# Merge stage of a diffusion block: first product in plain fp32, weights split for the second product alone, epsilon inside the square root

### What is the reference?

```python
def rmsnorm(x, g):
    xf = x.astype(jnp.float32)
    y = xf * lax.rsqrt(jnp.mean(xf * xf, axis=-1, keepdims=True) + RMS_EPS)
    return (y * g.astype(jnp.float32)).astype(x.dtype)

def merge_branches(y_na, y_hy, gate_logits, w_o_na, w_o_hy, w_out):
    g_na, g_hy = jnp.split(jax.nn.sigmoid(gate_logits), N_BRANCHES, axis=-1)
    return (g_na * (y_na @ w_o_na) + g_hy * (y_hy @ w_o_hy)) @ w_out
...
        x = x + g_mix * rmsnorm(merge_branches(y_na, y_hy, gl, *out_params), norm_mix_post[layer])
        h = modulate(rmsnorm(x, norm_ffn_pre[layer]), sh_ffn, sc_ffn)
        x = x + g_ffn * rmsnorm(conv_ffn(h, *ffn_params), norm_ffn_post[layer])
```

### What does the change do?

The first product uses plain fp32 matmuls, one in place of three, on unsplit weights and unsplit branch outputs; its weights come into a buffer of four chunks of their own (two chunks are there from before, as they were). Only the second product's weights and the feed-forward weights pass through the ring, and the order of the loads is new. GpSimd splits the ring's chunks after VectorE has set its small column tables. Epsilon is the bias of ScalarE's square root, which now reads the mean square from PSUM. The stages behind count the ring's chunks from 8 in place of 16.

```diff
--- before.py
+++ after.py
@@ -1913,12 +1913,12 @@
 
     d, vec, mod, corec = core.d, core.vec, core.mod, core.corec
     BANKS = 6
-    N_W = 2 * KD
+    RAW = 4
     with ExitStack() as ctx:
         sb, ps, sem, sems = scope(nc, ctx, "merge")
         ring = core.ring
         S, mm_done = ring.slots, ring.used
-        in_hi, in_lo = sb("in_hi", [P, KD, LOCAL], F32R), sb("in_lo", [P, KD, LOCAL], F32R)
+        w_raw, eps = sb("w_raw", [P, RAW, KD, P]), sb("eps", [P, 1])
         mix_hi, mix_lo = sb("mix_hi", [P, KD, LOCAL], F32R), sb("mix_lo", [P, KD, LOCAL], F32R)
         gated, mixed = sb("gated", [P, 2, 2, LOCAL]), sb("mixed", [P, 2, LOCAL])
         branch = core.branch
@@ -1932,13 +1932,14 @@
 
         BY_VECTOR = KD - 3
         PAIRS, pair_done, sq_x1 = KD // 2, sem("pair_done"), sb("sq_x1", [P, KD, LOCAL])
-        cols, in_split_hi, in_split_lo, gates_on, mixed_done, mix_hi_done, mix_lo_done = (
-            sem(n) for n in ("cols", "in_split_hi", "in_split_lo", "gates_on", "mixed_done", "mix_hi_done", "mix_lo_done"))
-        evac, squared, ms_mm, eps_added, rooted, rs_done, scaled, x1_done = (
-            sem(n) for n in ("evac", "squared", "ms_mm", "eps_added", "rooted", "rs_done", "scaled", "x1_done"))
+        raw_in = [sem(f"raw_in{b}") for b in range(RAW)]
+        cols, first_mm, gates_on, mixed_done, mix_hi_done, mix_lo_done = (
+            sem(n) for n in ("cols", "first_mm", "gates_on", "mixed_done", "mix_hi_done", "mix_lo_done"))
+        evac, squared, ms_mm, eps_set, rooted, rs_done, scaled, x1_done = (
+            sem(n) for n in ("evac", "squared", "ms_mm", "eps_set", "rooted", "rs_done", "scaled", "x1_done"))
         block_ctx = ExitStack()
         block = block_ctx.enter_context(nc.Block())
-        parts = ((core.y_na, 0), (core.y_hy, KH))
+        parts = (core.y_na, core.y_hy)
 
         def residual(engine, ops, chunks, scaled, x1_done):
 
@@ -1954,33 +1955,45 @@
 
         @block.sync
         def _(sp):
-            for c in range(EARLY, N_W):
-                ring.load(sp, c, d["w_merge"][c])
-                if c == EARLY:
-                    sp.dma_start(x1[:, :, :], d["xw"][:, :, ds(REACH_AT + 1, LOCAL)].rearrange("k p t -> p k t")).then_inc(x_in, 16)
-
+            def load_first(c):
+                if c - EARLY >= RAW:
+                    sp.wait_ge(first_mm, c - RAW + 1)
+                sp.dma_start(w_raw[:, (c - EARLY) % RAW, :, :], d["w_merge"][c]).then_inc(raw_in[(c - EARLY) % RAW], 16)
+
+            for c in range(EARLY, EARLY + RAW):
+                load_first(c)
+            for c in range(2):
+                ring.load(sp, c, d["w_merge"][KD + c])
+            sp.dma_start(x1[:, :, :], d["xw"][:, :, ds(REACH_AT + 1, LOCAL)].rearrange("k p t -> p k t")).then_inc(x_in, 16)
+            for c in range(2, S):
+                ring.load(sp, c, d["w_merge"][KD + c])
+            for c in range(EARLY + RAW, KD):
+                load_first(c)
+            for c in range(S, KD):
+                ring.load(sp, c, d["w_merge"][KD + c])
             for c in range(S):
-                ring.load(sp, N_W + c, d["w_up"][c])
+                ring.load(sp, KD + c, d["w_up"][c])
 
         @block.gpsimd
         def _(pool):
-            for c in range(N_W + S - 2):
-                ring.split_lo(pool, c, core.early[:, c, :, :] if c < EARLY else None)
+            pool.memset(eps[:, :], RMS_EPS).then_inc(eps_set, 1)
+            pool.wait_ge(cols, 4)
+            for c in range(KD + S - 2):
+                ring.split_lo(pool, c)
             residual(pool, nc.gpsimd, range(BY_VECTOR, KD), pool_scaled, pool_x1)
 
         @block.tensor
         def _(pe):
             for n in range(KD):
-                pe.wait_ge(ring.ready, n + 1)
+                if n >= EARLY:
+                    pe.wait_ge(raw_in[(n - EARLY) % RAW], 16 * ((n - EARLY) // RAW) + 16)
                 if n >= 3:
                     pe.wait_ge(gates_on, 2 * (n - 2))
+                w = core.early[:, n, :, :] if n < EARLY else w_raw[:, (n - EARLY) % RAW, :, :]
                 for m in range(2):
-                    for k in range(KH * m, KH * m + KH):
-                        if n == 0:
-                            pe.wait_ge(in_split_lo, m + 1)
-                        last = product(nc, acc[:, 2 * (n % 3) + m, 0:LOCAL], ring.hi[:, n % S, k, :], ring.lo[:, n % S, k, :],
-                                       in_hi[:, k, :], in_lo[:, k, :], k == KH * m, k == KH * m + KH - 1)
-                last.then_inc(mm_done, 1)
+                    for k in range(KH):
+                        last = nc.tensor.matmul(acc[:, 2 * (n % 3) + m, 0:LOCAL], w[:, KH * m + k, :], parts[m][:, k, :], start=(k == 0), stop=(k == KH - 1))
+                last.then_inc(first_mm, 1)
             pe.wait_ge(gates_on, 2 * KD)
 
             def mean_square(m, n):
@@ -1988,13 +2001,13 @@
                 nc.tensor.matmul(ms[:, m, 0:LOCAL], core.mean[:, :], sq[:, n % 2, :], start=(n == 0), stop=(n == KD - 1)).then_inc(ms_mm, 1)
 
             for n in range(KD):
-                pe.wait_ge(ring.ready, KD + n + 1)
+                pe.wait_ge(ring.ready, n + 1)
                 if n >= BANKS:
                     pe.wait_ge(evac, n - BANKS + 1)
                 for k in range(KD):
                     if n == 0:
                         pe.wait_ge(mix_lo_done, k + 1)
-                    last = product(nc, acc[:, n % BANKS, 0:LOCAL], ring.hi[:, (KD + n) % S, k, :], ring.lo[:, (KD + n) % S, k, :],
+                    last = product(nc, acc[:, n % BANKS, 0:LOCAL], ring.hi[:, n % S, k, :], ring.lo[:, n % S, k, :],
                                    mix_hi[:, k, :], mix_lo[:, k, :], k == 0, k == KD - 1)
                 last.then_inc(mm_done, 1)
                 if n:
@@ -2006,19 +2019,12 @@
 
         @block.scalar
         def _(act):
-            for m, (y, at) in enumerate(parts):
-                ring.split_hi(act, m, core.early[:, m, :, :])
-                nc.scalar.activation(in_hi[:, at:at + KH, :], y[:, :, :], ACT.Copy).then_inc(in_split_hi, 1)
-            for c in range(EARLY, S):
-                ring.split_hi(act, c)
-
             nc.scalar.activation(table_ahead[:, :], core.mean[:, 0:1], ACT.Sqrt)
             for n in range(KD):
-                act.wait_ge(mm_done, n + 1)
-                if n:
-                    ring.split_hi(act, n + S - 1)
                 act.wait_ge(mixed_done, n + 1)
                 nc.scalar.activation(mix_hi[:, n, :], mixed[:, n % 2, :], ACT.Copy).then_inc(mix_hi_done, 1)
+                if n < S:
+                    ring.split_hi(act, n)
 
             def square(m, n, src):
                 if m == 0 and n >= 2:
@@ -2026,29 +2032,27 @@
                 nc.scalar.activation(sq[:, n % 2, :] if m == 0 else sq_x1[:, n, :], src, ACT.Square).then_inc(squared, 1)
 
             for n in range(KD):
-                act.wait_ge(mm_done, KD + n + 1)
+                act.wait_ge(mm_done, n + 1)
                 if n == 0:
                     act.wait_ge(cols, 4)
                 nc.scalar.activation(branch[:, n, :], acc[:, n % BANKS, 0:LOCAL], ACT.Identity, scale=col[:, 3, n:n + 1]).then_inc(evac, 1)
                 square(0, n, acc[:, n % BANKS, 0:LOCAL])
-                if n:
-                    ring.split_hi(act, n + KD + S - 2)
-            act.wait_ge(eps_added, 1)
-            nc.scalar.activation(rs[:, 0, :], rs[:, 0, :], ACT.Sqrt).then_inc(rooted, 1)
+                if 0 < n < KD - 1:
+                    ring.split_hi(act, n + S - 1)
+            act.wait_ge(eps_set, 1)
+            act.wait_ge(ms_mm, KD)
+            nc.scalar.activation(rs[:, 0, :], ms[:, 0, 0:LOCAL], ACT.Sqrt, bias=eps[:, 0:1]).then_inc(rooted, 1)
             for n in range(KD):
                 if n < BY_VECTOR:
                     act.wait_ge(x1_done, n + 1)
                 else:
                     act.wait_ge(pool_x1, n - BY_VECTOR + 1)
                 square(1, n, x1[:, n, :])
-            act.wait_ge(eps_added, 2)
-            nc.scalar.activation(rs[:, 1, :], rs[:, 1, :], ACT.Sqrt).then_inc(rooted, 1)
+            act.wait_ge(ms_mm, KD + PAIRS)
+            nc.scalar.activation(rs[:, 1, :], ms[:, 1, 0:LOCAL], ACT.Sqrt, bias=eps[:, 0:1]).then_inc(rooted, 1)
 
         @block.vector
         def _(dve):
-            for m, (y, at) in enumerate(parts):
-                dve.wait_ge(in_split_hi, m + 1)
-                nc.vector.tensor_tensor(in_lo[:, at:at + KH, :], y[:, :, :], in_hi[:, at:at + KH, :].bitcast(F32), ALU.subtract).then_inc(in_split_lo, 1)
             nc.vector.tensor_scalar(col[:, 2, :], mod[:, SC_FFN:SC_FFN + KD, 0], 1.0, None, ALU.add).then_inc(cols, 1)
             nc.vector.tensor_copy(col[:, 1, :], mod[:, SH_FFN:SH_FFN + KD, 0]).then_inc(cols, 1)
             nc.vector.tensor_tensor(col[:, 3, :], mod[:, G_MIX:G_MIX + KD, 0], vec[:, VEC["mix_post"]:VEC["mix_post"] + KD], ALU.mult).then_inc(cols, 1)
@@ -2056,7 +2060,7 @@
```

(10 more changed lines are left out.)

### What did one profiled run look like?

The page is one execution under the profiler, slowest core; times in us unless marked ns, Lnnn a source line. Parts: engine busy times, 40 slices in busy tenths (PEclk is TensorE's granted clock), DMA queues, the critical chain, the costliest instruction groups (busy, mean ns, idle before and its releaser), DMA issues. The chain is left out here.

```text
span 1079.6 us, 13227 instructions; the slowest of 8 cores (1064.8 to 1079.6 us)
## 1 busy us (share of the span) xinstructions
PE 902.0 (84%) x5014; PEld 725.2 (67%) x5014; DVE 741.5 (69%) x1004; ACT 411.5 (38%) x677; POOL 471.6 (44%) x243
## 2 busy tenths in 40 slices
PE   5697489999995799997798983899678499997995
PEld 1131268878882566575797982388578399997995
DVE  5768696786845789994877877377582569877003
ACT  0469353332311332210533104155534366665332
POOL 0059581303000158782134005223355469886782
PEclk9899689999996899999898996689898799999998
DMA  6938620200006223222847871023253146665461
GB/s 181 294 132 227 214 78 1 78 1 1 1 1 173 97 79 116 79 78 59 292 130 205 247 233 50 22 67 105 98 156 102 56 148 185 179 188 161 147 186 39
DMA packets 54664, 131.87 MB, mean 122 GB/s; under 512 B 6269, under 2 KB 12037, under 8 KB 54535
## 3 DMA queue, kind: packets, MB, share of 16 engines
q1 hardware_dynamic: 49591, 119.22, 36.4%
q10 hardware_dynamic: 5010, 11.81, 3.5%
HBM read 122.48 MB, written 5.77 MB: 119 GB/s over the span
## 5 line engine op out<-in xcount | busy, mean ns | idle before, releaser
L1208 POOL TENSOR_TENSOR ring_w_lo<-ring_w_raw,ring_w_hi 128x1024 fp32r<-128x1024 f32 x80 | 194.4, 2438 | 78.9 <-ACT ring_w_hi L1203 78.3
L1203 ACT ACTIVATE ring_w_hi<-ring_w_raw 128x1024 fp32r<-128x1024 f32 x80 | 84.3, 1057 | 75.5 <-DMA ring_w_raw<-in_w_down 37.1
L134 PE MATMUL hyin_acc<-hyin_act_hi,hyin_w_hi 128*128 128x512 f32 x256 | 103.3, 403 | 7.3 <-DVE hyin_act_lo L758 6.3
L134 PE MATMUL up_acc<-ffn_hi,ring_w_hi 128*128 128x258 f32 x352 | 100.9, 287 | 6.4 <-DVE ffn_lo L2188 5.6
L135 PE MATMUL hyin_acc<-hyin_act_lo,hyin_w_hi 128*128 128x512 f32 x256 | 100.9, 394 | 0.0
L136 PE MATMUL hyin_acc<-hyin_act_hi,hyin_w_lo 128*128 128x512 f32 x256 | 100.9, 394 | 0.0
L136 PE MATMUL up_acc<-ffn_hi,ring_w_lo 128*128 128x258 f32 x352 | 100.1, 284 | 0.0
L135 PE MATMUL up_acc<-ffn_lo,ring_w_hi 128*128 128x258 f32 x352 | 100.1, 284 | 0.0
L979 PE MATMUL hy_own<-hy_x_own,hy_w_own 128*128 128x260 f32 x320 | 75.7, 392 | 5.8 <-DMA hy_w_own<-in_w_in 5.7
L979 PEld LDWEIGHTS hy_own<-hy_x_own,hy_w_own 128*128 128x128 f32 x320 | 62.2, 195 | 23.3 <-DMA hy_w_own<-in_w_in 7.5
L134 PEld LDWEIGHTS up_acc<-ffn_hi,ring_w_hi 128*128 128x128 f32 x352 | 67.4, 192 | 7.2 <-issue 6.0
(11 more groups left out here) (393 smaller groups left out, 2558.2 us busy)
## 6 DMA issues: line engine op xcount, KB each, us to landing
ring_w_raw<-in_w_up SPq DMA_DIRECT2D x44, 512.0 KB, 3.6
loc_wm_and_sum<-in_w_mod SPq DMA_DIRECT2D x64, 256.0 KB, 3.9
ring_w_raw<-in_w_down SPq DMA_DIRECT2D x22, 512.0 KB, 3.6
hy_w_own<-in_w_in SPq DMA_DIRECT2D x20, 512.0 KB, 3.7
filt_wm<-in_w_mod SPq DMA_DIRECT2D x8, 1024.0 KB, 13.1
ring_w_raw<-in_w_merge SPq DMA_DIRECT2D x14, 512.0 KB, 3.6
hy_kc<-scratch_kc SPq DMA_DIRECT2D x9, 512.0 KB, 6.1
att_bias<-in_rpb SPq DMA_DIRECT2D x16, 288.0 KB, 2.8
```

The source lines that it names most:

```text
L134: nc.tensor.matmul(out, w_hi, x_hi, start=first, stop=False)
L1203: self.nc.scalar.activation(self.hi[:, slot, :, :], self.raw[:, slot, :, :] if there is None else there, ACT.Copy).then_inc(self.hi_done, 1)
L1208: self.nc.gpsimd.tensor_tensor(self.lo[:, slot, :, :], self.raw[:, slot, :, :] if there is None else there, self.hi[:, slot, :, :].bitcast ...
```

### What were the times without the change?

| | before |
|---|---|
| time, median of 3 | 1083.15 us (1082.39 to 1085.16) |
| profiled execution | 1081.4 us |
| its span, slowest core (3) | 1079.6 us |
| spans of the eight cores | 1064.8 to 1079.6 us |
| TensorE busy | 902.0 us (84%) |
| VectorE busy | 741.5 us (69%) |
| ScalarE busy | 411.5 us (38%) |
| GpSimd busy | 471.6 us (44%) |
| mean granted TensorE clock, core 3 | 0.918 |
| merge stage on core 3 | from 770.9 to 859.0 us |

### What was predicted before the run?

VectorE, not TensorE, was taken to limit the merge's first product. The second product's end moving from 841.5 to about 828 (13.5 us), plus 0.7 us from the constant, with everything behind shifting along, gave 1069 us, range 1065.5 to 1074.

### Did it help?

The edit saved 0.67% of the run time.

The kernel after took 1076.09 us in the median of 20 runs, the kernel before 1081.76 us in 20 beside it. The ratio of the compared executions is 0.9933, with a 95% interval of 0.9915 to 0.9952: faster by 0.7%, some 7 us, half of what was forecast.

The account below looks back on a forecast made before the run.

Parts of the forecast that it names:

- Start: Start of the merge: TensorE, 6.13 us late for the input splits before, starts at about 771.0.
- matmul price: Merge's first product: a plain fp32 matmul of 260 columns costs about 0.45 us, so 64 take 28.5 us.
- constant: Tail of the merge: the constant's own pass, 0.43 us with its hand-over, goes twice from the chain, 0.7 us.
- a last gating at 801.5: End of the merge's first product: the product ends near 800.5 and its last gating near 801.5.
- VectorE needs 2 to 3.5 us per chunk, less than TensorE's 3.6: Merge's first product: VectorE falls from 4.1 us per chunk to below TensorE, as GpSimd splits five chunks instead of twelve.
- 6.8 MB in 21 us at 325 GB/s, just in time: Loads up to the last first-product weights: 6.8 MB take 21 us at the start's 325 GB/s, just in time.
- The strongest rival: Weight loads at half rate with eight cores pulling; last two plain weights at 813, about 1085 us; chance of slower 0.03.
- ScalarE's stand: In the slower case, ScalarE would stand in order behind a late weight chunk.
- The second product at 25.5: Merge's second product: it runs on without a cold clock, and 28.0 us become about 25.5.
- Everything behind shifts along: Stages behind the merge: they shift along with its earlier end.

Follow-up runs that it names:

- the repeat: The kernel after, unchanged, measured once more beside the kernel before: ratio 0.9936 (0.9907 to 0.9965).
- the first comparison: The main measurement of the kernel after, with the whole change, against the kernel before: 1076.09 against 1081.76 us, ratio 0.9933.

### Why was the prediction half right?

The stage, below, is the time from attention's last matmul to the second reciprocal of the merge; the gap is TensorE's idle time between the two products; the gated sum is VectorE's addition of the two gated results of a chunk.

**What brought the gain: shown, and as forecast.** The change made the kernel 0.7% faster (ratio 0.9933, 0.9915 to 0.9952) because it takes GpSimd's weight splits away from VectorE and lets TensorE start without input splits, not because it has fewer matmuls. Of the 10.9 us that the stage lost in the mean of the cores, 7.1 are the gap between the products (9.1 to 2.0) and 4.7 the earlier start (6.1 to 1.4); the first product itself got 2.8 us longer. In the kernel before, leaving out two thirds of the first product's matmuls moved nothing (ratio 0.9973, 0.9941 to 1.0005; the second product still began 43.4 us after attention), while cutting the long GpSimd additions to an eighth, with every matmul in place, gave 0.9884 (0.9844 to 0.9924, two compared executions). There the gated sum fell from 2520 to 428 ns and the stage from 88.9 to 75.3 us. The kernel after with its GpSimd additions cut in the same way had a stage of 75.2 us: once those additions are out of the way, the rest of the change (an earlier start and a shorter tail against a first product of 30.0 us in place of 25.2, with 1.9 us of waiting for late weights in it) neither gains nor loses in the stage. The Trainium skill, page "SBUF — State Buffer", section "Who interferes with whom", says that a VectorE instruction with two SBUF inputs and a GpSimd instruction that reads SBUF shut each other out for the length of one; the trace agrees: the sum of two SBUF tiles takes 2.5 us beside a split and 0.43 without, while the gating, with one input in PSUM, took 0.42 us throughout. That the earlier start comes from the missing input splits is read from the waits (TensorE waited 6.13 us for them before); no run changed them alone.

**Start, matmul price and constant: close.** TensorE was forecast to start 1.4 us after attention and did. A plain matmul was put at 0.45 us and took 0.435, though the row it was read from gives 0.47 (7.80 us for 33 records, two per matmul), so that the size was luck in part; undisturbed, the first product took 28.1 us where 29.5 had been forecast. The tail was to lose 0.7 us by the constant in the square root, and did (17.7 to 17.0). The forecast's own terms, a last gating at 801.5 and a second product of 25.5 us, end at 827 and not at the 828 that it used, which made it a microsecond more cautious than its terms.

**"VectorE needs 2 to 3.5 us per chunk, less than TensorE's 3.6": wrong, and in the mean of the cores the larger error.** It counted how many splits there are (five instead of twelve) and not how they fall. A split of a weight chunk begins about 1.4 us after the start of the high part of the gated sum that it follows in ScalarE's order, and the next chunk's gated sum about 1.6 us after it, so where VectorE is in arrears it meets the split every time: 4.1 us per chunk, the pace of before. It comes into arrears since ScalarE waits, in its fixed order, 3.3 to 7.0 us for the load of the first chunk of the second product's weights, between two high parts; this is read from the timelines, and no run moved that load. On cores 4 and 7 of the kernel after, the gap was so 5 us. With the splits cut to an eighth in the kernel after, the gap was 0.8 us on every core and the stage 75.2 us instead of 78.0; in the comparison with the kernel before the ratio was 0.9906.

**"6.8 MB in 21 us at 325 GB/s, just in time": wrong, and the error that the slowest core showed.** TensorE waited for a late plain weight chunk on all cores, 0.5 to 5.1 us, 1.9 in the mean, and after a long wait it went on at a lower clock: four matmuls took 3.81 us instead of 1.90, at a granted clock of 0.50. On core 3 the first product so took 35.3 us, and its stage 80.6 where 75.2 had been forecast. Two terms were off. The forecast let the bytes flow from the start, and they came 0.9 to 2.5 us after the first load was issued, which it left out and "just in time" had no room for. The rate was right only in the mean of the cores (6.84 MB in 21.1 us, an estimate from slices of the trace): core 3 moved 291 GB/s and needed 23.5 us. Its 2.5 us to the first bytes and 2.5 us of slower transfer make up its wait of 5.1. The rate had been read on a core whose neighbour had begun its merge 12 us earlier. In the kernel after, core 5 moved 366 GB/s over 8 us while core 4 moved 2, and cores 2 and 3, which began 0.7 us apart, 307 and 309, then 294 and 269; and when two neighbours began 15.9 us apart, in the kernel with short splits, both moved the whole 6.84 MB at 377 to 388 GB/s and waited for nothing. The Trainium skill, page "HBM Reference", section "Specifications (TRN2)", says that two cores of a domain share its bandwidth, and gives about 358 GB/s for each with both streaming; the traces agree that neighbours slow each other, but cores 2 and 3 moved 269 to 309 here, and the measurement decides. No run moved the start of one core alone, so the neighbour's part is read from these rows. The strongest rival named this wait and ScalarE's stand, but priced it at a halved rate and some 16 us; it was real and small.

**The two errors don't add but overlap.** Without the last two weight loads alone the first product fell to 28.1 us, and the stage did not shorten (78.3 us), since VectorE's arrears then opened a gap of 3.8 us on average and the second product began with a low clock (28.0 us instead of 26.6). With both taken away the stage was 73.4 us on all cores, below the 75.2 that had been forecast for core 3, and the ratio 0.9866 (two compared executions). "The second product at 25.5" was thus 26.0 where no long gap stood before it; on the kernel after's cores with gaps of about 5 us it was 27.3 and 28.3.

**"Everything behind shifts along": not quite.** The stages behind took 1.0 and 1.4 us more in two traces of the kernel after (207.8 us before); 0.7 and 0.9 of it lie between the last matmul of the feed-forward's first product and the first of its second (5.9 us before), with much spread between the cores (4.6 to 6.4 us before, 5.8 to 7.6 after). And the time is that of the slowest core: the mean over the cores fell by 9.8 us in the repeat, the slowest core's median by 8.6 there and by 6.6 in the compared executions of the first comparison (1081.7 to 1075.1). The stage had been even over the cores, 87.6 to 90.2 us; now it is 74.5 to 80.6, longest on core 3, which was also last out of attention. In 8 of 41 compared executions of kernels with the change, and in none of 33 of the kernel before in the experiments, a pair of neighbours ran at 0.90 to 0.91 of the clock and one of them ended last. Why the stages behind grew and whether the change draws that pair's clock down stays open.

The range, 1065.5 to 1074, was too narrow: it took two unproved joints as given, the weights in time and the splits spread evenly.

### What carries over to other kernels?

Ask not how many of another engine's long instructions are left but when they start relative to the instruction that they shut out: two loops that hand work to each other fall into step, and five splits in step cost as much per chunk as twelve. A load rate read from one core holds for a core with a quiet neighbour; if a change packs loads closer, price them at the rate of both together, and add the time from the issue to the first bytes (0.9 to 2.5 us here). And before counting a removed wait as gain, look at what stands right behind it: here each of two waits hid part of the other.

### What did the hardware show that was not expected?

- Two plain fp32 records, one matmul of 258 columns, took 0.435 us, against 0.357 for three fp32r matmuls of 0.119 us: the plain form is the dearer one on TensorE, by 22%, and was still worth it here for what it spares the other engines.
- Three of the four table instructions of VectorE on 128x8 elements took 2.3 to 2.4 us on core 3 of the kernel before, beside GpSimd's splits, and all four 0.17 us after, without them.
- After a wait of 5.1 us TensorE's next four plain matmuls took 3.81 us, the granted clock being 0.50 over those 4 us; after 2.9 us in another kernel the next four took 2.83 us, and the four behind them 2.81.
- Of two neighbouring cores the one that began its merge 3.6 to 6.0 us later had the longer first product: 34.1 against 29.1, 34.7 against 29.5, 32.9 against 29.7 us in three traces. In these traces the first bytes came some 1.9 to 2.9 us after the issue on the later core of a pair whose neighbour was loading, and 0.9 to 1.8 us on the earlier one. Two pairs of the kernel after that began 6.7 and 6.9 us apart don't show it (28.9 against 30.1 and 28.9 against 29.2 us, the later core first), and cores 2 and 3 of another execution, 15.9 us apart, both took 28.2.
